# Hybrid decoder layer with a 32-expert MoE: gate and up weights loaded in halves, slots released by halves

## Time and profile before

| | before |
|---|---|
| median of 3 runs | 743.82 us |
| the profiled execution, its own time | 743.77 us |
| its span in the profile | 741.9 us |
| TensorE (PE) busy | 657.4 us, 89% |
| VectorE (DVE) busy | 232.0 us, 31% |
| ScalarE (ACT) busy | 137.1 us, 18% |
| all DMA | 168.22 MB, mean 227 GB/s |
| mean granted TensorE clock | 0.963 of full speed |

### The profile page before, as it was taken

How to read it: one execution, slowest core, us unless ns; L and a number is a source line. 1 busy time by engine, 2 the same in 40 slices (tenths; PEclk the granted TensorE clock), 3 DMA queues, 4 the chain that set the end, 5 groups by cost and what they waited for, 6 DMA issues and landing times.

```text
span 741.9 us, 8295 instructions
## 1 busy us (share of the span) xinstructions
PE 657.4 (89%) x3495; PEld 456.3 (62%) x3495; DVE 232.0 (31%) x510; ACT 137.1 (18%) x336; POOL 13.1 (2%) x18
## 2 busy tenths in 40 slices
PE   3999999999999999999999986978868769878894
PEld 2588878855878888888888445625425344352342
DVE  2006345444567634454211134202102101011323
ACT  3014122222231141212000020111010010110304
POOL 1000000000111101000000000000000000000000
PEclk9999999999999999999999995989989998998998
DMA  8963373242433056063198873399999999999101
GB/s 257 338 166 110 114 263 143 92 158 94 106 114 114 1 116 226 0 227 114 26 345 311 344 267 153 137 423 423 421 418 424 420 421 421 420 422 404 61 0 57
DMA packets 63038, 168.22 MB, mean 227 GB/s; under 512 B 22334, under 2 KB 27928, under 8 KB 50584
## 3 DMA queue, kind: packets, MB, share of 16 engines
q1 hardware_dynamic: 63000, 167.68, 60.3%
HBM read 166.62 MB, written 1.05 MB: 226 GB/s over the span
## 4 chain that ended last, share of the span: by engine, by line
PE 70%; DMA 19%; SPq 5%; DVE 3%; ACT 2%; issue 1%; DVEq 0%; ACTq 0%
PE ps L585 68%; DMA s_wslot<-w_exp_up 12%; DMA s_work<-w_exp_up 3%; DMA s_segments<-w_exp_up 2%; SPq L469 2%; DMA s_cst<-cst 1%; PE ps L659 1%; SPq L521 1%; SPq L522 1%; ACT s_xn L1139 1%; SPq L480 0%; SPq L496 0%; ACT L1143 0%; ACT s_work L1181 0%; DVE s_x L1868 0%
## 5 line engine op out<-in xcount | busy, mean ns | idle before, releaser
L585 PE MATMUL ps<-s_hT,s_wslot 128*128 128x256 f32 (+1 forms) x976 | 211.6, 384 | 4.0 <-DMA s_wslot<-w_in 3.4
L585 PEld LDWEIGHTS ps<-s_hT,s_wslot 128*128 128x128 f32 (+1 forms) x976 | 178.8, 188 | 30.3 <-DMA s_wslot<-w_in 3.7
L585 PE MATMUL ps<-s_work 128*32 128x512 f32 (+9 forms) x288 | 79.7, 460 | 7.5 <-DMA s_wslot<-w_exp_up 5.0
L585 PE MATMUL ps<-s_wslot,s_work 128*32 128x512 f32 (+1 forms) x368 | 69.2, 618 | 14.7 <-DMA s_wslot<-w_exp_up 6.6
L585 PE MATMUL ps<-s_wslot,s_hT 128*128 128x512 f32 (+1 forms) x224 | 68.0, 460 | 0.1
L585 PEld LDWEIGHTS ps<-s_work,s_xn 128*128 128x128 f32 x256 | 61.9, 334 | 4.1 <-issue 2.3
L585 PE MATMUL ps<-s_work,s_xn 128*128 128x128 f32 x256 | 61.6, 401 | 1.0 <-DVE s_work L1848 1.0
L585 PE MATMUL ps<-s_segments,s_work 128*32 128x512 f32 (+2 forms) x144 | 55.7, 536 | 6.8 <-DMA s_wslot<-w_exp_up 6.8
L585 PEld LDWEIGHTS ps<-s_wslot,s_hT 128*128 128x128 f32 x224 | 35.3, 192 | 29.3 <-issue 28.8
L585 PEld LDWEIGHTS ps<-s_wslot,s_work 128*32 128x32 f32 x368 | 19.5, 119 | 38.7 <-issue 37.5
L585 PE MATMUL ps<-s_yT_a,s_work 128*128 128x512 f32 x64 | 31.5, 617 | 10.4 <-DVE s_x L1868 9.2
(11 more groups left out here) (299 smaller groups left out, 678.6 us busy)
## 6 DMA issues: line engine op xcount, KB each, us to landing
s_wslot<-w_in SPq DMA_DIRECT2D x12, 2048.0 KB, 8.3
s_wslot<-w_exp_gate SPq DMA_DIRECT2D x19, 1024.0 KB, 12.6
s_wslot<-w_exp_up SPq DMA_DIRECT2D x19, 1024.0 KB, 14.6
s_wslot<-w_exp_down SPq DMA_DIRECT2D x19, 1024.0 KB, 11.8
s_work<-w_exp_gate SPq DMA_DIRECT2D x7, 1024.0 KB, 13.1
s_work<-w_exp_up SPq DMA_DIRECT2D x7, 1024.0 KB, 14.4
s_work<-w_exp_down SPq DMA_DIRECT2D x7, 1024.0 KB, 11.9
s_segments<-w_exp_gate SPq DMA_DIRECT2D x6, 1024.0 KB, 12.2
```

Source lines behind the costliest of these rows:

```text
L585: return pe.matmul(out, lhsT, rhs, start=start, stop=stop, skip_group_check=True)
```

```diff
-            def load_gate_up(e):
+            def load_gate_up_half(e, half):
 
                 slot, quad = e_slot[e % NSLOT], e // 4
                 if e >= NSLOT:
-                    sp.wait_ge(gu_done, (e - NSLOT) // 4 + 1)
-                sp.dma_start(slot[:, 0:2048], w_gate[e]).then_inc(ld_gu[quad % 2], 16)
-                sp.dma_start(slot[:, 2048:4096], w_up[e]).then_inc(ld_gu[quad % 2], 16)
+                    sp.wait_ge((gu_half, gu_done)[half], (e - NSLOT) // 4 + 1)
+                c = slice(half * 1024, (half + 1) * 1024)
+                sp.dma_start(slot[:, 0:2048][:, c], w_gate[e][:, c]).then_inc(ld_gu[quad % 2], 16)
+                sp.dma_start(slot[:, 2048:4096][:, c], w_up[e][:, c]).then_inc(ld_gu[quad % 2], 16)
+
+            def load_gate_up(*experts):
+                for half in range(2):
+                    for e in experts:
+                        load_gate_up_half(e, half)
...
-            for e in range(5, 8):
-                load_gate_up(e)
+            load_gate_up(5, 6, 7)
             for e in range(5, 8):
                 load_down(e)
             for quad in range(2, QUADS):
-                for e in range(4 * quad, 4 * quad + 4):
-                    load_gate_up(e)
+                load_gate_up(*range(4 * quad, 4 * quad + 4))
                 for e in range(4 * quad, 4 * quad + 4):
                     load_down(e)
...
-                pe.wait_ge(ld_gu[k % 2], 128 * (k // 2 + 1))
+                pe.wait_ge(ld_gu[k % 2], 256 * (k // 2 + 1))
...
                         last = mm(ps[r, k % 2, :], gath[:, c, r], w[i][:, :, c, :], c == 0, c == KD - 1)
+                    if c == 3:
+                        last.then_inc(gu_half, 1)
                 last.then_inc(gu_done, 1)
```

More of the change, by code:

```diff
@@ L311, in hybrid_layer @@
         rt_done, rt_sub, rt_exp, rt_d, rt_e = sem("rt_done"), sem("rt_sub"), sem("rt_exp"), sem("rt_d"), sem("rt_e")
+        gu_half = sem("gu_half")
         gu_done, silu_done, act_done, down_done, sc_done, acc_done = (
```

## The result

| | before | after |
|---|---|---|
| median of 5 runs | 744.53 us | 751.53 us (748.48 to 753.54) |
| the profiled execution, its own time | 743.77 us | 751.53 us |
| its span in the profile | 741.9 us | 749.7 us |
| DMA packets | 63038 | 72254 |

The changed kernel is slower: ratio 1.0088, 95% interval 1.0064 to 1.0112. The forecast was 745.0 us with a range up to 750.0.

The account below looks back on a forecast made before the run. The prediction took DMA bandwidth to bound the expert stage. From 743.8 us it subtracted 2.0 for the earlier stream start and added 3.2 for 4 KB rows, giving 745.0 us, range 741.2 to 750.0.

Parts of the forecast that it names:

- the early start: Start of the expert 5 to 7 load stream: first issue 3.5 us earlier, 2.0 us left after the down weights' wait.
- bound by the DMA stream: Expert stage from 476 us on: 16 DMA engines busy without a gap at about 422 GB/s, everything behind moves with them.
- releases in later groups: Gate/up loads of later groups: earlier releases only lengthen a queue that is never empty, so no gain.
- 4 KB rows would move at about 411 GB/s: Gate and up loads of the 24 experts still to come: 122.5 us in place of 119.3 at 422 GB/s, 3.2 us more.
- may add a little: Gate and up loads: twice the number of DMAs might cost slightly more; no size given.
- the full 3.5 us: Start of the stream: whole earlier issue perhaps kept if group 0's down step also ends earlier; part of the faster case.
- the 741.3 stated: Strongest opposite case, in us: 4 KB rows as fast as 8 KB, only the early start left; over 0.3% faster given 0.22.

## Why the prediction was wrong

The main cause of the loss is how the halves read memory. Each half load takes 4 KB of every 8 KB, and where such loads begin, the DMA engines were busy for a share of 0.86 to 1.01 but moved only 241 to 284 GB/s over 4 us; later, in the middle of group 1's weights, the changed kernel moved 325 where the kernel before had 432. With everything else of the change kept and only the halves made contiguous in memory, the kernel took 745.84 us in place of 751.53: 5.7 of the 7.0 us. The row size adds 3.8 us, and the early start gives 1.8 us back; these three, each taken from a run of its own, come to 7.7 us beside 7.0 measured, and the two last are known to 1.4 us each.

- That the expert stage is bound by the DMA stream, so that releases in later groups gain nothing: right. The engines were 101 to 102% busy from 500 to 670 us before and after. But the forecast also had these releases only lengthen a queue that is never empty, and in the new order they are needed: with all halves released at the end of gate/up the queue ran dry ahead of several groups, and the kernel took 767.74 us.
- That the early start would be worth 2.0 us, since the down weights behind it still wait for group 0's down step: right as a mechanism, and in size as far as the runs tell. With contiguous halves for group 1 alone the kernel went from 744.93 to 743.10 us, 1.8 us. In the change as made it came to nothing: group 1 landed 20.3 us after its first issue in place of 17.2. With the skipping halves of experts 5 to 7 alone the kernel stood at 745.22 beside 745.45 us.
- That 4 KB rows would move at about 411 GB/s and cost 3.2 us: right. 4 KB rows in whole DMAs moved at 409 GB/s and cost 3.8 us. The Trainium skill, in "DMA: Bandwidth & Descriptors", section "Why small descriptors are slow (HBM only)", names a fixed cost of about 3 cycles per packet, beside 32 bytes per beat. By that, an estimate is (128 + 3) x 2 beats for 8 KB in 4 KB rows and 256 + 3 in one row, 1.2% more. The trace agrees in direction and shows more: 422 against 409 GB/s, 3%.
- That splitting the loads costs no more than the shorter rows, and "may add a little" for the number of DMAs: this is the step that failed. How the halves lie in memory was priced at nothing. The rate came from whole 8 KB rows and from the output weights, whose two loads take 2 KB of every 4 KB of memory; they skip too, but the stretch that was read, 389 GB/s from 390 to 394 us, lies 8 us behind their issue at 382, so it showed no slow start. The added time comes in two places, by the traces of the changed kernel and of the one with contiguous halves. At the start of the stream group 1 took 20.3 us from first issue to landing, against 17.7 with contiguous halves (489.86 - 472.18): 2.6 us. From there to the landing of group 7 it is 2.7 us more, with 30.97 us per group from group 2 on against 30.43; the rate dips where a group's first halves come up (293 GB/s from 502 to 504 us, 332 from 574 to 576, 356 from 604 to 606, at shares of 0.98 to 1.01), and with contiguous halves it is 408 to 410 there.
- The number of DMAs is not it: with contiguous halves of 512 KB the groups were 30.43 us apart, as with 4 KB rows in DMAs of 1 MB (30.46). The Trainium skill, in "DMA: Bandwidth & Descriptors", section "Measured (HBM→SBUF, 128 partitions, SWDGE, issued from GpSimd)", advises transfers of 1 MiB or more for at least 75% of peak. No run here shows a loss from 512 KB where the queue stays full.
- The range, 741.2 to 750.0 us, held one uncertainty, the rate at 4 KB; the access pattern was not among the costs, so it ended below the measured 751.53. Its lower end does not follow from the forecast's own terms: the early start alone gives 743.8 - 2.0 = 741.8 us, the full 3.5 us give 740.3, and neither is the 741.3 stated.

What stays open is why skipping reads are slow: no run here looks inside the memory. It is shown that they are slowest where the queue starts from empty (241 to 284 GB/s, against 293 to 356 in the dips of the full stream). How much they cost in all depends on what is around them: with both halves of an expert back to back, the kernel took 751.42 us against 749.28 with the same rows in whole loads, only 2.1 us more (with overlapping intervals), and from group 3 on groups were 30.4 us apart, where the changed kernel, with all first halves ahead of all second halves and with the early release, has 31.0. Which of these two makes the difference was not tested.

## What to carry to other kernels

When a load is cut in two, look at what each part reads in memory, not only at its size: choose the split so that each part is one contiguous stretch (here by splitting the contraction over halves first and partitions second, and gathering the activations to match), and price row length and contiguity as two costs. In a stream that is bound by bandwidth an earlier release is worth only what it moves the start, less the next wait behind it. And where a queue issues in program order, count the bytes queued ahead of each wait: moving half of a load behind another wait can empty the queue.

## What the runs showed of the hardware that was not expected

- A DMA engine's busy share does not tell its rate: at a share of 1.02 the changed kernel moved 325 GB/s in 482 to 486 us, and the one with contiguous halves 413 in the same stretch at the same share.
- The order of halves without the early release took 767.74 us, 22 us over the kernel before. 16 of these come on top of the changed kernel: 5.5 us from the later first issue (477.44 against 471.92), the rest between groups 1 and 7, where the queue ran dry in places: 32.6 us per group, against 30.97 in the changed kernel and 29.85 before.
- Group 0's gate/up is 7.12 us where the granted clock is at full speed (2.4 GHz) all through, as in the kernel before and the changed one (1.00 from 470 to 474), and longer where it is not. In the run without early release, the chain and the stretch read:

```profile
468.61 8.81 PE ps L590 x64
```

```profile
470.00:474.00 4.00, 4.00 (x32) 1.12 (x28) 1.48 (x4) 0.00 (x0) 0.00 (x0) 0.74 0.01 4
```

  The granted clock of that run was 1.00 from 466 to 468 us, TensorE then sat idle for 1.2 us until the gathered tokens had been copied, and from 470 to 472 it was granted 0.50 (1.2 GHz). The kernel before had the same idle time and kept 1.00, and why is not shown. This moves the start of the stream by 1.7 us from one profiled execution to another (7.12 us in three of the eight kernels, 8.58 to 8.81 in five), and may be one reason why runs of one kernel differ by up to 7 us.
